# Bias tables of an attention layer: strided loads of a replicated copy replaced by skewed loads and a flip product on TensorE

**Trace summary.** How to read it: one execution, slowest core, us unless ns; L and a number is a source line. 1 busy time by engine, 2 the same in 40 slices (tenths; PEclk the granted TensorE clock), 3 DMA queues, 4 the chain that set the end, 5 groups by cost and what they waited for, 6 DMA issues and landing times.

```text
span 2058.1 us, 26496 instructions
## 1 busy us (share of the span) xinstructions
PE 2023.3 (98%) x9422; PEld 1648.9 (80%) x9422; DVE 1392.3 (68%) x2323; ACT 793.2 (39%) x1493; POOL 162.8 (8%) x146
## 2 busy tenths in 40 slices
PE   8999999999999999999898999999999999999998
PEld 6878888888888777777676888887878888888886
DVE  7976666666988454666875443458876676666876
ACT  6343333234455343443545122134433323334453
POOL 1000000000022000141430000012000000000011
PEclk9999999999999999999999999999999999999998
DMA  5233243267434210100114111123233233267433
GB/s 184 77 127 132 101 142 114 77 206 250 159 128 154 93 42 31 41 32 32 47 56 145 41 52 51 51 88 113 82 118 110 95 108 108 77 226 253 135 103 118
DMA packets 89244, 221.11 MB, mean 107 GB/s; under 512 B 11839, under 2 KB 11875, under 8 KB 87328
## 3 DMA queue, kind: packets, MB, share of 16 engines
q1 hardware_dynamic: 69568, 164.66, 23.6%
q10 hardware_dynamic: 14480, 46.16, 6.3%
q0 software_dynamic: 5072, 8.68, 1.3%
HBM read 164.35 MB, written 59.01 MB: 109 GB/s over the span
## 4 chain that ended last, share of the span: by engine, by line
PE 91%; DVE 5%; issue 1%; ACT 1%; DMA 1%; POOL 0%; POOLq 0%; ACTq 0%; DVEq 0%; SPq 0%
PE bank L1954 20%; PE bank L1956 20%; PE bank L1955 20%; PE bank L1900 9%; PE bank L1902 9%; PE bank L1901 9%; PE bank L2104 1%; PE bank L2141 1%; PE bank L2117 1%; DVE op_l L1366 0%; PE bank L2167 0%; DVE B_l L1331 0%; DVE sp L1737 0%; DMA z_in<-gz 0%; DVE B_l L1360 0%
## 5 line engine op out<-in xcount | busy, mean ns | idle before, releaser
L1900 PE MATMUL bank<-xh,wh 128*128 128x512 f32 x640 | 256.4, 401 | 0.0
L1954 PE MATMUL bank<-B_h,op_h 128*128 128x512 f32 x624 | 245.8, 394 | 8.5 <-DVE op_l L1366 8.2
L1954 PE MATMUL bank<-T_h,op_h 128*128 128x512 f32 x640 | 249.6, 390 | 1.9 <-DVE U L1457 1.9
L1901 PE MATMUL bank<-xl,wh 128*128 128x512 f32 x640 | 250.6, 391 | 0.0
L1902 PE MATMUL bank<-xh,wl 128*128 128x512 f32 x640 | 250.4, 391 | 0.0
L1955 PE MATMUL bank<-T_l,op_h 128*128 128x512 f32 x640 | 249.2, 389 | 0.0
L1956 PE MATMUL bank<-T_h,op_l 128*128 128x512 f32 x640 | 249.2, 389 | 0.0
L1955 PE MATMUL bank<-B_l,op_h 128*128 128x512 f32 x624 | 243.8, 391 | 0.0
L1956 PE MATMUL bank<-B_h,op_l 128*128 128x512 f32 x624 | 243.7, 391 | 0.0
L1954 PE MATMUL bank<-gs_h,op_h 128*128 128x512 f32 x616 | 240.7, 391 | 0.7 <-DVE gs_l L1400 0.7
L1956 PE MATMUL bank<-gs_h,op_l 128*128 128x512 f32 x616 | 239.9, 389 | 0.0
(11 more groups left out here) (207 smaller groups left out, 3518.7 us busy)
## 6 DMA issues: line engine op xcount, KB each, us to landing
gr<-g_ops SPq DMA_DIRECT2D x154, 256.0 KB, 2.7
raw<-stream SPq DMA_DIRECT2D x56, 512.0 KB, 3.5
gate<-ffn_in SPq DMA_DIRECT2D x44, 512.0 KB, 4.0
up<-ffn_in SPq DMA_DIRECT2D x44, 512.0 KB, 4.9
g_ops<-tT SPq DMA_DIRECT2D x78, 256.0 KB, 2.0
g_ops<-gb SPq DMA_DIRECT2D x58, 256.0 KB, 5.1
A<-ffn_down ACTq DMA_DIRECT2D x6, 1536.0 KB, 7.2
h_spill<-h ACTq DMA_DIRECT2D x32, 256.0 KB, 2.2
```

What stands on the lines that cost most here:

```text
L1900: nc.tensor.matmul(out, wh[slot][:, cols], hi, start=first, stop=False)
L1901: nc.tensor.matmul(out, wh[slot][:, cols], lo, start=False, stop=False)
L1954: nc.tensor.matmul(out, op_h[slot][:, cols], hi, start=first, stop=False, skip_group_check=True)
```

**Timings so far.**

| | before |
|---|---|
| time, median of 3 (range) | 2059.87 us (2059.71 to 2060.19) |
| profiled execution: its own time, its span | 2059.87 us, 2058.1 us |
| TensorE products busy | 2023.3 us (98%) |
| VectorE busy | 1392.3 us (68%) |
| ScalarE busy | 793.2 us (39%) |
| POOL busy | 162.8 us (8%) |
| granted TensorE clock, mean | 0.995 |
| chain that ended last | TensorE 91%, VectorE 5%, issue 1%, ScalarE 1%, DMA 1% |

**Reference program.**

```python
def rel_bias_block(table, dist, stride, h0, h1):
    b = table[t5_bucket(dist * stride)][..., h0:h1]
    return jnp.transpose(b, (2, 0, 1))          # (H, BLOCK, 2*BLOCK), BLOCK = 128

dist = qi + BLOCK - ki                            # query row qi, key column ki
logits = einsum(q, k) * hd ** -0.5 + bias         # outside the band: -inf
```

**Patch.**

`bias_rep` and the three strided loads are gone. POOL reads `vec` from DRAM so that partition p holds `vec[p : p + 256]` of each head (`skew`, four transfers of five heads), into SBUF from the end of the group P5 on. It also makes `flip`, a 128x128 matrix with ones on the antidiagonal. Ten plain float32 products `flip x skew`, two heads each, turn the order of the partitions round into PSUM banks 2, 5, 6 and 7, and VectorE copies each to its table (for heads 8 to 11 only the right half). In `PLAN` they stand where jobs 4 and 5 and the tables' event stood, with job 4 behind the fourth and job 5 behind the eighth. The first q-k product waits for all ten copies.

```diff
@@ attention_plan
-    job(2)
-    plan.append(("tables",))
+    for i in range(HEADS // 2):
+        plan.append(("m", "bias", i))
+        if i in (3, 7):
+            job()
     refill()
@@
+BIAS_BANK = (2, 5, 6, 7)
+
 def misc_bank(m):
-    return 7
+    return BIAS_BANK[m % 4] if M_EVENTS[m][1] == "bias" else 7
@@ build
+    skew = place("skew", [P, HEADS, 2 * P], at(120))
+    flip = place("flip", [P, P], at(140))
@@ POOL
-            for n in range(5):
-                pool.wait_ge(step_done, PLAIN_STEPS + 14 * n + 14)
-                pool.dma_start(bias_rep[4 * n:4 * n + 4], bass.AP(tensor=bias_rows.tensor, offset=bias_rows.offset + 4 * n * VEC,
-                                                                 ap=[[VEC, 4], [0, P], [1, VEC]])).then_inc(rep_out, 16)
-
-            def table(dst, first_head, heads, first_key, keys):
-                pool.dma_start(dst, bass.AP(tensor=bias_rep.tensor, offset=bias_rep.offset + first_head * P * VEC + P - 1 + first_key,
-                                            ap=[[VEC - 1, P], [P * VEC, heads], [1, keys]])).then_inc(tables_in, 16)
-
             add_squares(1, 0)
+            pool.wait_ge(op_low, ops_to(0, GROUP_END["P5"]))
+            nc.gpsimd.memset(flip[:], 0.0).then_inc(flip_made, 1)
+            for n in range(4):
+                pool.wait_ge(op_low, ops_to(0, GROUP_END["P5"] + 2 * n))
+                pool.dma_start(skew[:, 5 * n:5 * n + 5, :], bass.AP(tensor=bias_rows.tensor, offset=bias_rows.offset + 5 * n * VEC,
+                                                                    ap=[[1, P], [VEC, 5], [1, 2 * P]])).then_inc(skew_in, 16)
+            pool.wait_ge(flip_made, 1)
+            nc.gpsimd.affine_select(out=flip[:], in_=flip[:], compare_op=ALU.not_equal, fill=1.0,
+                                    base=1 - P, pattern=[[1, P]], channel_multiplier=1).then_inc(flip_made, 1)
             add_squares(1, 1)
-            pool.wait_ge(rep_out, 16 * 5)
-            pool.wait_ge(op_low, ops_to(0, GROUP_END["P3"]))
-            table(bias_A[:], 0, 2 * A_SLOTS, 0, 2 * P)
-            table(bias_2[:], 2 * A_SLOTS, A_SLOTS, P, P)
-            table(bias_B[:], 3 * A_SLOTS, B_HEADS, 0, 2 * P)
@@ VectorE
-                elif e[0] == "tables":
-                    dve.wait_ge(tables_in, 48)
-                    nc.vector.memset(bias_2[HD:, :, 0:HD], NEG).then_inc(mask_set, 1)
-                    dve.wait_ge(mask_set, 1)
@@
+                    if e[1] == "bias":
+                        n = e[2]
+                        src = bank[misc_bank(m)][:].rearrange("p (h k) -> p h k", h=2)
+                        if n < 4:
+                            nc.vector.tensor_copy(bias_A[:, 2 * n:2 * n + 2, :], src).then_inc(m_out, 1)
+                        elif n < 6:
+                            nc.vector.tensor_copy(bias_2[:, 2 * n - 8:2 * n - 6, :], src[:, :, P:]).then_inc(m_out, 1)
+                            if n == 5:
+                                dve.wait_ge(m_out, m + 1)
+                                nc.vector.memset(bias_2[HD:, :, 0:HD], NEG).then_inc(mask_set, 1)
+                                dve.wait_ge(mask_set, 1)
+                        else:
+                            nc.vector.tensor_copy(bias_B[:, 2 * n - 12:2 * n - 10, :], src).then_inc(m_out, 1)
@@ TensorE
+                    if c == 0:
+                        pe.wait_ge(m_out, HEADS // 2)
@@
+                    if e[1] == "bias":
+                        if e[2] == 0:
+                            pe.wait_ge(skew_in, 64)
+                            pe.wait_ge(flip_made, 2)
+                        last = nc.tensor.matmul(bank[misc_bank(m)][:], flip[:], skew[:, 2 * e[2]:2 * e[2] + 2, :].rearrange("p h k -> p (h k)"),
+                                                start=True, stop=True)
```

More of the change, by code:

```diff
@@ L330, with build @@
 RESULT_ORDER = [(0, k) for k in range(KT)] + [(1, k) for k in (4, 5, 6, 2, 7, 3, 0, 1)]
-def build(nc, xT, ffn_in, ffn_down, stream, gains, b_in, sinks, rel_bias, onehot, bias_rows, bias_rep, h_spill, g_ops, gz, outT):
+def build(nc, xT, ffn_in, ffn_down, stream, gains, b_in, sinks, rel_bias, onehot, bias_rows, h_spill, g_ops, gz, outT):
     f32, f32r = mybir.dt.float32, mybir.dt.float32r
@@ L457, in build @@
         rows_out = sem("rows_out")
-        rep_out = sem("rep_out")
-        tables_in = sem("tables_in")
+        skew_in = sem("skew_in")
         spilled = sem("spilled")
@@ L494, in build @@
         h_added = sem("h_added")
+        flip_made = sem("flip_made")
         h_back = [sem("h_back0"), sem("h_back1")]
@@ L1806, in _ @@
                     dve.wait_ge(m_done, m + 1)
-                    if e[1] == "v":
+                    if e[1] == "bias":
[11 more added lines that the diff above has]
+                            nc.vector.tensor_copy(bias_B[:, 2 * n - 12:2 * n - 10, :], src).then_inc(m_out, 1)
+                    elif e[1] == "v":
                         u, hf = e[2], e[3]
@@ L2078, in _ @@
             for e in PLAN:
-                if e[0] in ("mix", "w", "exp", "den", "tables"):
+                if e[0] in ("mix", "w", "exp", "den"):
                     continue
@@ L2276 @@
     bias_rows = nc.dram_tensor("bias_rows", (HEADS, VEC), mybir.dt.float32, kind="Internal").ap()
-    bias_rep = nc.dram_tensor("bias_rep", (HEADS, P, VEC), mybir.dt.float32, kind="Internal").ap()
     h_spill = nc.dram_tensor("h_spill", (P, KT, SEQ), mybir.dt.float32, kind="Internal").ap()
@@ L2281 @@
     outT = nc.dram_tensor("outT", (D_MODEL, SEQ), mybir.dt.float32, kind="ExternalOutput").ap()
-    build(nc, *args, bias_rows, bias_rep, h_spill, g_ops, gz, outT)
+    build(nc, *args, bias_rows, h_spill, g_ops, gz, outT)
     r = run_bass_kernel_spmd(nc, [arrays], core_ids=[0])
```

**Outcome.** The kernel now needs 0.52% more time.

The changed kernel takes 2071.46 us (2070.49 to 2071.71 over 5 executions), the kernel before 2059.87 us (2059.66 to 2060.73); the ratio is 1.0052, 95% interval 1.0041 to 1.0062. It is slower, by 8 to 13 us. Over all 27 executions of the changed kernel on record the median is 2070.58 us (2069.55 to 2072.29), and the ratio fits that one: 2070.58 / 2059.87 = 1.0052.

The account below looks back on a forecast made before the run. The prediction took TensorE to set the time where the change acts, with removed transfers worth 0. Its sum was 2059.9 + 8.6 (products) + 0.9 (last copy) = 2069.4 us, within 2066.5 to 2073.0, slower at 92%.

Parts of the forecast that it names:

- What bounds the kernel there: Around the tables, 657 to 691 us: TensorE is busy for all 34 us, so work added to it is paid in full.
- The size of one product: On TensorE around the tables: a plain float32 product of 128x512 costs 0.86 us, so ten add 8.6 us.
- The copies: On VectorE: ten PSUM copies of 0.68 us; eight or nine hide, the last delays the first q-k product by 0.9 us.
- What is removed: Five replications (143 to 295 us), three strided loads (664 to 666 us) and VectorE's wait for them: gain 0.
- POOL and the new loads: POOL's new issues and flip matrix fall into 19.7 and 12.6 us of idle time; skewed loads have over 20 us to land.
- The strongest way to end not slower: TensorE's 9.7 us idle, 900 to 1110 us, swallows the delay if set by transfers: near 2061 us; given little chance.
- Its two terms: Added before the first q-k product: 8.6 us for ten products on TensorE and 0.9 us for the last copy.

**Why the prediction was right, and what its sum left out.**

The main cause of the measured outcome is time added to TensorE. The ten plain float32 flip products take 8.6 us of an engine that had no idle time there. Put alone into the kernel before, ten such products moved the first q-k product, which follows the tables, 8.7 us later (673.22 against 664.55 us after the program's first sum of squares), and the kernel took 2070.4 us. Issued twice in the changed kernel they moved it another 8.6 us (682.62 against 674.02), and it took 2078.7 us. Taken out of the changed kernel, only 2.7 us of delay were left in that place, 2.33 of them idle time that taking them out had itself made or lengthened. A further 0.8 us in the changed kernel is TensorE's wait for the tenth copy; from there to the end the delay is not won back.

Point by point:

- **What bounds the kernel there.** The prediction said that TensorE is busy without a gap around the tables and that added work is paid in full. Right: it was busy for 34.00 of 34 us there (657 to 691 us) before the change, and neither the ten products alone (8.7 us) nor the doubled ones (8.6 us more) were hidden at all.
- **The size of one product.** The prediction took 0.86 us for a plain float32 product of 128x512 from the one sum of squares in the stretch. Right: each product is two instructions, and eight of these took 3.43 us, 0.43 us each, at a granted clock of 1.00. The Trainium skill, "FP8 and Floating Point Precision", section "TensorE Precision Notes", says that true float32 takes four passes through the array, and "TensorE: Matmul & The Clock Gate", section "Wait — 56ns, not 53.3ns?", gives 215.7 ns from start to start for 512 columns at full clock. Four passes would be 0.863 us, an estimate from those two pages, and the trace agrees (3.43 / 4 = 0.858 us).
- **The copies.** The prediction said that eight or nine of the ten copies hide behind products and that the last costs about 0.9 us before the first q-k product. Right, with a slightly large size: nine hid, and the idle time was 0.78 us. With the wait reduced to nine copies the idle time was gone and the q-k product came 0.85 us sooner.
- **What is removed.** The prediction gave the five replications and three strided loads a worth of 0. Right: with the replications gone from the kernel before it took 2060.5 us, ratio 1.0002 (0.9993 to 1.0012). The strided loads were not taken out alone. But in the kernel before the memset that waited for them began only after a scaling that started at 691.58 us, and the last of them had landed by about 677 us. And with all the old transfers kept, ten added products put the first q-k product at 673.22 us, against 673.17 us in the changed kernel without the wait for the tenth copy: removing the old transfers gave nothing there.
- **POOL and the new loads.** The prediction let POOL's new work and the skewed loads fall into idle time. Right: POOL still idled 4.41 us before its next sum, and the last load was issued 48 us before its first use.
- **The strongest way to end not slower.** The prediction named TensorE's 9.7 us of idle time late in the attention as what could swallow the delay. It didn't: from the first q-k product to the first product of the merge behind the attention it took 415.1 us in the changed kernel, against 415.1 and 414.1 us in two traces of the kernel before; to the end it took 1367.7 us, against 1366.6 and 1366.3 us. With the products doubled, 8.6 us more of delay, these were 413.9 and 1367.0 us. So the waits moved along with the products. That they do so because they are for work of the other engines that itself depends on the products is the prediction's reason; it fits, but no run tests it by itself.
- **What the sum left out.** The forecast of 2069.4 us lies 2.1 us under the median of the first five executions, 2071.46 us, and 1.2 us under that of all 27, 2070.58 us. Its two terms measured 8.6 and 0.8 us, so of the 10.7 us between the kernels about 1.3 us have no term. Where they come from stays open. Each variant had some such surplus: its time rose by 0.6 to 1.8 us more than its first q-k product moved, even that of the kernel before without its replications (2060.5 us, with the q-k product in place), while the intervals of the ratios are about 4 us wide or wider. Single executions spread as far, and the granted clock goes with it: of 19 of the kernel before, those with a mean clock of 0.996 took 2059.2 to 2059.4 us and those with 0.994 took 2061.3 to 2061.4 us.
- **Where it stands in the two traces.** Of the 11.0 us between the spans, 0.44 us arose before the first product of the program (7.51 against 7.95 us). Three variants of the changed kernel started it at 7.57 to 7.60 us, so that part is the execution's. About 1.1 us arose behind the first q-k product, 0.8 of them in the ending, by which is meant all from the last sums of squares on. In the ending TensorE issues small products at a clock that falls from its full 2.4 GHz to 1.2 GHz (granted 1.00 and 0.50) at a moment that varies: the ending took 16.8 us in one trace of the kernel before and 17.6 us in another, 17.6 us in the changed kernel, and 16.7 us in the changed kernel with doubled products. So the long ending needs no change. What the lower clock costs shows in the merge of the kernel before: after idle time and at a mean granted clock of 0.57 (1124 to 1128 us) fp32r products came every 0.43 us, and every 0.23 us once the clock was at 1.00 again. The Trainium skill, "TensorE: Matmul & The Clock Gate", section "Wait — 56ns, not 53.3ns?", has 426.7 ns from start to start of 512 columns at 1.2 GHz against 215.7 ns at 2.4 GHz. The trace agrees within 0.02 us.

**What to carry to other kernels.**

Before moving a rearrangement from DMA to the engines, look for who waited for the DMA. Here nobody did: taking out five transfers that wrote every row 128 times gave 0.1% at most, while ten products put on the engine without idle time were paid in full, 8.6 us. Price a plain float32 product from one in the same trace and not from its fp32r neighbours, as it cost 0.86 us against 0.23 us here. If products and copies must be added, let the first consumer wait only for the banks that it writes, and read differences of a microsecond from the trace at fixed marks, since two executions of one kernel differ by as much. A median that lies above the shift at the marks, as here by 1.2 us, is then seen for what it is: a part not yet explained.

**What the runs showed of the hardware that I had not expected.**

- Ten products of 128x512 with four banks in turn and a copy behind each ran with no loss beyond the last copy. The copy (0.68 to 0.69 us) is shorter than the product (0.86 us). The last two copies each started after an idle time of 0.17 us in which VectorE waited for their product.
- The granted clock was lower in one trace than in the others at a place where their programs are the same: 0.91 against 1.00 between 10 and 30 us, and the first sum of squares then started at 28.68 us, against 26.92 us in the kernel before.
- VectorE's copy of 128x512 float32 took 0.68 to 0.69 us from PSUM. With the products left out, and the copies made from SBUF, two took this much time:

```profile
693.49 0.75 DVE L1817 COPY bias_B<-skew 128x512 f32<-128x512 f32 x2
```
